# Feed-forward products with 368, 368 and 352 columns in place of 364, 364 and 360

### What does this kernel compute?

```python
D_MODEL = 1024
DEPTH = 2
D_FF = -(-8 * D_MODEL // (3 * 256)) * 256          # 2816

def swiglu(h, wg, wu, wd):
    return (jax.nn.silu(h @ wg) * (h @ wu)) @ wd

for layer in range(DEPTH):
    ...
    yp = yp + swiglu(rmsnorm(yp, norm_ffn[layer]), w_gate[layer], w_up[layer], w_down[layer])
    ys = ys + swiglu(rmsnorm(ys, norm_ffn[layer]), w_gate[layer], w_up[layer], w_down[layer])
```

### What does the change do?

The number of tokens whose low parts stand behind each high half goes from 92 to 96. The layout of a chunk becomes `[high 0:272 | low 96][high 272:544 | low 96][low 352]`; all slices that use LOW and WIDE follow.

```diff
-LOW = 92
+LOW = 96
 WIDE = HT + LOW
```

### Where does the old version spend its time?

How to read it: one execution, slowest core, us unless ns; L and a number is a source line. 1 busy time by engine, 2 the same in 40 slices (tenths; PEclk the granted TensorE clock), 3 DMA queues, 4 the chain that set the end, 5 groups by cost and what they waited for, 6 DMA issues and landing times.

```text
span 1336.9 us, 24040 instructions
## 1 busy us (share of the span) xinstructions
PE 1295.0 (97%) x9474; PEld 1244.8 (93%) x9474; DVE 749.0 (56%) x1152; ACT 507.5 (38%) x892; POOL 146.2 (11%) x154
## 2 busy tenths in 40 slices
PE   7987989999999999999999999999999999999998
PEld 6876668999999999999999988999899999999998
DVE  5888765745553355556654343588555543555522
ACT  7333453253332234333434434732433422334311
POOL 3970002500000000003200000034000000000000
PEclk9998999999999999999999999999999999999999
DMA  6547111442333223333222221223332322322332
GB/s 180 122 65 142 33 38 32 121 120 79 94 99 101 69 81 91 94 103 87 49 80 50 64 61 55 66 81 95 111 88 84 112 87 69 94 87 85 111 94 68
DMA packets 231688, 115.06 MB, mean 86 GB/s; under 512 B 34564, under 2 KB 228568, under 8 KB 231592
## 3 DMA queue, kind: packets, MB, share of 16 engines
q1 hardware_dynamic: 229208, 113.46, 30.8%
q10 hardware_dynamic: 2416, 0.70, 0.4%
HBM read 107.77 MB, written 7.38 MB: 86 GB/s over the span
## 4 chain that ended last, share of the span: by engine, by line
PE 81%; DVE 7%; ACT 4%; issue 3%; DMA 2%; POOL 1%; SPq 1%; ACTq 0%; DVEq 0%; POOLq 0%
PE ps L1921 23%; PE ps L1924 17%; PE ps L1922 11%; PE ps L2465 11%; PE ps L316 5%; PE ps L785 4%; PE ps L1060 1%; DVE wlo L645 1%; DMA s_u<-u_scratch 1%; DMA wraw<-in_w_gate 1%; PE ps L2741 1%; PE ps L2628 1%; PE ps L2603 1%; ACT at_p L1312 0%; PE ps L978 0%
## 5 line engine op out<-in xcount | busy, mean ns | idle before, releaser
L1921 PE MATMUL ps<-xx,whi 128*128 128x364 f32 x1408 | 349.1, 328 | 3.5 <-DVE wlo L275 3.5
L1924 PE MATMUL ps<-xx,wlo 128*128 128x272 f32 x1408 | 287.7, 285 | 0.0
L1924 PEld LDWEIGHTS ps<-xx,wlo 128*128 128x128 f32 x1408 | 248.8, 188 | 0.0
L1922 PE MATMUL ps<-xx,whi 128*128 128x360 f32 x704 | 230.7, 328 | 0.0
L1921 PEld LDWEIGHTS ps<-xx,whi 128*128 128x128 f32 x1408 | 217.4, 188 | 4.3 <-issue 2.2
L2122 DVE TENSOR_TENSOR low<-ps,low 128x544 f32<-128x544 f32 x88 | 63.8, 725 | 216.0 <-ACT low L2159 216.0
L275 DVE TENSOR_TENSOR wlo<-wraw,whi 128x1024 fp32r<-128x1024 f32 (+1 forms) x118 | 164.4, 1393 | 13.1 <-ACT whi L270 12.7
L2158 ACT COPY low<-ps 128x184 f32<-128x184 f32 x112 | 35.1, 313 | 347.3 <-PE ps L1924 347.3
L270 ACT CAST whi<-wraw 128x1024 fp32r<-128x1024 f32 (+1 forms) x118 | 135.4, 1148 | 39.4 <-PE ps L316 32.1
L1922 PEld LDWEIGHTS ps<-xx,whi 128*128 128x128 f32 x704 | 132.1, 188 | 0.0
L1921 PE MATMUL ps<-hx,whi 128*128 128x364 f32 x528 | 130.3, 327 | 0.0
(11 more groups left out here) (568 smaller groups left out, 2189.5 us busy)
## 6 DMA issues: line engine op xcount, KB each, us to landing
wraw<-in_w_gate SPq DMA_DIRECT2D x88, 256.0 KB, 3.0
wraw<-in_w_up SPq DMA_DIRECT2D x88, 256.0 KB, 3.1
wraw<-in_w_down SPq DMA_DIRECT2D x32, 384.0 KB, 3.7
wraw<-in_w_in_odd SPq DMA_DIRECT2D x48, 256.0 KB, 3.1
wraw<-in_w_down SPq DMA_DIRECT2D x32, 320.0 KB, 3.1
wraw<-in_w_in_even SPq DMA_DIRECT2D x20, 256.0 KB, 4.3
wraw<-in_w_out_odd SPq DMA_DIRECT2D x16, 256.0 KB, 3.0
ev_xs<-in_x_prompt SPq DMA_DIRECT2D x4, 512.0 KB, 6.6
```

The costliest lines, as they stand in the source:

```text
L1921: pe.matmul(K.ps[:, 2 * s + h, 0:WIDE], K.whi[s][:, k, :], a[:, k, h * WIDE:(h + 1) * WIDE], start=first, stop=False)
L1922: pe.matmul(K.ps[:, 4 + s, 0:2 * T - 2 * WIDE], K.whi[s][:, k, :], a[:, k, 2 * WIDE:2 * T], start=first, stop=last)
L1924: ins = pe.matmul(K.ps[:, 2 * s + h, 0:HT], K.wlo[s][:, k, :], a[:, k, h * WIDE:h * WIDE + HT], start=False, stop=last)
```

### What were the times without the change?

| | before |
|---|---|
| time, median of three | 1341.87 us |
| span of the profiled execution | 1336.9 us |
| PE busy | 1295.0 us, 97% |
| DVE busy | 749.0 us, 56% |
| ACT busy | 507.5 us, 38% |
| L1922, 128x360 matmuls on xx | x704 |
| L1922, 128x360 matmuls on hx | x264 |
| L2158 ACT COPY, 128x184 | x112, 313 ns each |
| DMA queues | 86 GB/s over the span |

### Faster or slower?

The edit cost 1.0% of the run time.

The kernel with 368, 368 and 352 columns took 1357.35 us (median of six, 1354.9 to 1363.4); the kernel before took 1344.46 us over six executions, its first three among them (1339.76 to 1347.35). The ratio is 1.010 (95% interval 1.008 to 1.013): about 13 us slower. The span of the profiled execution, which took 1354.9 us, is 1353.1 us, against 1336.9.

The account below looks back on a forecast made before the run. The prediction took TensorE's stream of matmuls to bound the kernel where the change acts. From 1341.9 us it took 0 to 1.9 us for the odd widths or start, giving about 1341.0 us, range 1337.0 to 1343.5.

Parts of the forecast that it names:

- What limits the time: In the wide products TensorE sets the time, so only the pitch of its matmuls counts: 740 ns a chunk, 716 us in total.
- The copies on ScalarE: Scalar copies of the low parts go from 184 and 360 columns to 192 and 352, same sum; nothing reaches the end.
- a matmul costs its columns plus a fixed 11.7 ns: Wide chunks: five matmuls, 1,632 columns, cost 738 ns before and after; odd widths or starts cost at most 2 ns.
- The fast one: Wide chunks: widths charged in 16-column steps, only 352 saves, 6.7 ns a chunk, 6.5 us, 1335.4; faster by over 0.2%: 0.24.
- The slow one: Wide chunks: a matmul's price grows faster than its columns; 4 ns a chunk, 3.9 us, 1345.8; slower by over 0.2%: 0.12.

### Why was the prediction wrong?

The prediction said 1341.0 us, no change, with slower by over 0.2% at 12 in 100. The kernel became 1% slower, about 13 us.

**What limits the time: right.** The prediction let only TensorE's stream count where the change acts. The loss is all in the 968 chunks of the wide products: 753.2 ns each after, 740.0 before, 12.8 us together. No wait of TensorE for another engine grew by more than 0.2 us, and a kernel of the matmuls alone, with the other engines idle, took the same 740 and 753 ns.

**The copies on ScalarE: right.** The copy of the low parts went from 313 to 319 ns and reached nothing.

**The step that failed: a matmul costs its columns plus a fixed 11.7 ns.** From 70 ns over the columns for six equal matmuls, the prediction took the same share for every matmul of the wide chunk, found 738 against the 740 measured, and concluded that five matmuls with 1,632 columns must cost the same again, with 2 ns at most at stake. The remainder is no constant. The kernel before showed it already: its five matmuls cost 15, 14, 12, 13 and 6 ns over their columns. In the change it went from 60 to 73 ns a chunk; in one stream of 368 columns it ran from 10 to 18 ns a matmul as nothing but the place of the operand was moved. That the kernel before came to nearly five times 11.7 was luck of its layout: its widths settle at 740 ns as they lie, where sixteen placings of the same widths against the weights average 748.6.

**The rivals.** The fast one charged widths in steps of 16 columns, so that the 352 would save 6.7 ns a chunk. Steps of 16 columns' time are there: in streams of one width 360, 364 and 368 columns all took 166.7 ns at about half of the placings and 352 took 160.0. But the step goes with the placing too, 368 costs 1.7 ns more than 364 on the mean, and the chunk, which the rule makes cheaper, became 13 ns dearer. The slow one named the right side, with 4 ns a chunk for a price that grows faster than the columns. That is not the cause either: 392, 392 and 304 columns, 120 tokens behind each half, are still more unequal and took 736.7 ns a chunk and 0.9975 of the time before (0.9958 to 0.9992).

**The cause.** What a matmul costs over its columns depends on how its reads of the activations fall against the loading of the weights: on the distance of the two addresses modulo 64 columns (256 bytes), and on the order of the matmuls. In the records of both kernels the next load of weights starts 3 ns (median) after a matmul's start and lasts 187 to 191 ns, so every load runs beside a read of activations. The new width moved every block behind the first, from columns 364 and 728 to 368 and 736, and changed the time from load to load; the stream settled at 753 ns in place of 740. Four findings show that it is this and not the widths:

- With the changed widths and addresses kept and only the order of the five matmuls altered, the kernel took 740.1 ns a chunk and 0.999 of the time before (0.997 to 1.001). The loss was gone.
- With the old widths kept and the activations moved by 8 columns, the kernel took 746.9 ns and 1.007 (1.004 to 1.010). Half of the loss a chunk was there without the change.
- With the changed widths and the activations moved by 16 columns, it took 743.4 ns and 1.002 (1.001 to 1.004). Three quarters of the loss were gone.
- In matmuls alone, moving activations and weights by the same 16, 32 or 48 columns gave back 753 and 740 exactly, while moving either alone by 16 gave 743 to 753; over all sixteen shifts the changed widths averaged 747.9 ns and the old ones 748.6.

**How far that goes.** Shown is the dependence, and that it is on the two operands' relative place. The order of the matmuls also sets the order in which the accumulators in PSUM are written; nothing separates that from the reads, though the shifts leave PSUM as it is and move the pace by themselves. How the two reads hold each other up inside the memory was not seen; a collision of reads in parts of the memory that repeat every 256 bytes would fit, and is only argued. Nor can the pace be worked out ahead: the same pattern of 366, 366 and 356 columns settled at 740 ns in one stream and 750 in another, and the old widths moved by 8 columns at 753 in matmuls alone and 747 in the full kernel.

The Trainium skill's page "TensorE: Matmul & The Clock Gate" says, under "Step-by-step: what each phase is for", that loading the next tile's weights takes no read bandwidth from the running matmul, since each has its own port. For these 32-bit operands the traces do not show the two as independent: the weights' address alone, moved by 16 columns, changed a chunk of the old widths from 740 to 753 ns. No run measured the bandwidth itself. The same page gives, under "Back-to-back issue gap", columns / 2.4 + 2.5 ns as the isolated gap of a single matmul at the full clock; here, with a weight load for each, the surplus was 10 to 18 ns for 368 columns.

**The range.** 1337.0 to 1343.5 us was drawn around one mechanism. Orders and widths in the matmul-only kernel spread from 737 to 760 ns a chunk, so a change to this layout could move the kernel by anything from about -3 to +19 us (an estimate: -3.3 and +20 ns times 968) with no column added.

### What carries over to other kernels?

Where a stream of 32-bit matmuls, each with its own weight load, sets the time, "the same columns in as many matmuls" settles it only to some 3% (736.7 to 760.0 ns for the same 1,632 columns): the widths, the starts modulo 64 columns against the weights, and the order each shift the pace by several ns a matmul. Measure the chunk's pitch from the starts in the timeline, and when a harmless change of layout costs 1%, try another order or a shift of one operand by 4 to 60 columns before blaming the widths. A few hundred matmuls of each layout in one kernel without the rest show the candidates at once; here that found the cure for the change and a layout 0.25% faster than the kernel before, 392, 392 and 304 columns.

### What did the runs show of the hardware that was not expected?

- Most settled chunks take whole multiples of 6.67 ns (16 cycles at 2.4 GHz): 740.0, 746.7, 753.3, 760.0. Others repeat after two or more chunks and take such a multiple together (737 and 750 in turn, 1486.7 for the two; once seven chunks, 5280 ns).
- A row length that isn't a multiple of 64 columns shows as a beat: with 1,104 columns in place of 1,088 the chunks of 364, 364 and 360 columns repeated in fours, 746, 729, 742, 743 ns.
- The pace is a settled state that a stream reaches within some six chunks, and one pattern can have two: with the activations moved by 8 columns, 364, 364 and 360 columns ran at 747 ns in the kernel, with 29 chunks at 753, and at 753 in matmuls alone.
